# A 0/1 matrix multiplied with itself into a free bank, in front of known waits of TensorE

## The diff under test

A constant tile `still` (the identity as float32r) is set early by VectorE. `hold` issues a number of matmuls of that tile with itself, repeated to 512 columns, into a bank whose contents nobody reads; `hold_for` takes the bank that the next dense stage writes first, and waits until that bank has been emptied. The calls stand in front of waits that TensorE has in the kernel before (those in the attention run twice, `i` being 0 and 1); together they issue 148 matmuls. The value of `last_read` is the same as before in every call that uses it.

```diff
+    still = at("still", [P, P], F32R)
...
+        def hold(y, count):
+
+            for _ in range(count):
+                pe.matmul(y[:, :].rearrange("p (b n) -> p b n", b=4), still[:, :],
+                          still[:, :].unsqueeze(1).to_broadcast([P, 4, P]), start=True, stop=True)
+
+        def hold_for(stage, count):
+
+            n = FIRST[stage]
+            pe.wait_ge(evac[2 * (GROUP[n] % 2)], GROUP[n] // 2)
+            hold(piece_bank(n, 0), count)
...
-            last_read = FIRST[stage] + start + count - 1 if stage in READ else None
+            last_read = FIRST[stage] + 3 if stage in READ else None
...
         product("in_u", 1, x_hi, x_lo, start=3)
+        pe.wait_ge(still_set, 1)
+        hold_for("a_out", 8)
         pe.wait_ge(lnv_done, 1)
...
+        hold_for("a_out", 15)
         product("a_out", 4, x_hi, x_lo, (x_done, XW["mixed"]))
...
                     j = 4 * h + jj
+                    if j == 14:
+                        hold_for(f"o{i}", 8)
                     y = aux(f"q_bc{i}", j)
+                    if j == 0:
+                        hold(y, 6)
                     pe.wait_ge(dq_done, 16 * i + j + 1)
...
             mm.then_inc(aux_ready, 1)
+            hold_for(f"o{i}", 19)
             for j in range(4):
                 tt, mt = j // 2, j % 2
                 y = aux(f"p_t{i}", j)
...
+        hold_for("pw2", 6)
         channel_sum("ln_a1", cv, {6: [(samples_done, 1), job_out("pconv", 1)], 7: [job_out("pconv", 2)],
...
+        hold_for("pw2", 15)
         product("pw2", 4, x_hi, x_lo, (x_done, XW["conv"]))
...
+        hold(bank[0], 6)
         pe.wait_ge(mask_done, 1)
...
+            if opens:
+                hold(bank[0], 7)
             indices(ps, 0, first=opens)
+            if opens:
+                hold(bank[0], 25)
             tokens_turned(ps, 0, 0)
...
         dve.wait_ge(consts, 2)
+        dve.tensor_copy(still[:, :], ident[:, :]).then_inc(still_set, 1)
```

More of the change, by code:

```diff
@@ L358, in build_step @@
     y_stored, taps_done = sem("y_stored"), sem("taps_done")
-    x_read = sem("x_read")
+    x_read, still_set = sem("x_read"), sem("still_set")
     fin_start, fin_sum, fin_root, fin_done = (sem(n) for n in ("fin_start", "fin_sum", "fin_root", "fin_done"))
```

## The program it belongs to

```python
# A 0/1 matrix multiplied with itself into a free bank, in front of known waits of TensorE
h += token_mixer_i(rmsnorm(h))      # layer 0: chunked gMLP, layer 1: Conformer convolution
h += cross_attn(rmsnorm(h), mem K/V)  # 4 heads over 256 memory tokens
h += channel_mixer_i(rmsnorm(h))    # layer 0: dense SwiGLU (2816), layer 1: top-2-of-8 experts (3584)

def cross_attention(h, k, v, w_q, w_o):
    q = (h @ w_q).reshape(b, s, XATTN_HEADS, XATTN_HEAD_DIM)
    p = jax.nn.softmax(jnp.einsum('bshd,bmhd->bhsm', q, k) * (XATTN_HEAD_DIM ** -0.5))
    return jnp.einsum('bhsm,bmhd->bshd', p, v).reshape(b, s, D_MODEL) @ w_o

def moe_swiglu(h, w_router, w_gate, w_up, w_down):
    top_v, top_i = lax.top_k(h @ w_router, TOP_K)
    ...
```

## Where the time went without the edit

| | before |
|---|---|
| median of 3 runs (lowest to highest) | 1767.14 us (1765.73 to 1769.75) |
| profiled execution, its time / its span | 1764.98 us / 1763.2 us |
| mean granted TensorE clock, share of full | 0.984 |
| TensorE matmul busy | 1678.0 us (95%), 9458 matmuls |
| VectorE busy | 1414.9 us (80%) |
| ScalarE busy | 1109.9 us (63%) |
| chain that ended last, by engine | TensorE 83%, VectorE 11%, ScalarE 3%, DMA 1%, issue 1% |

### One profiled run, no edit

The page is one execution under the profiler, slowest core; times in us unless marked ns, Lnnn a source line. Parts: engine busy times, 40 slices in busy tenths (PEclk is TensorE's granted clock), DMA queues, the critical chain, the costliest instruction groups (busy, mean ns, idle before and its releaser), DMA issues.

```text
span 1763.2 us, 23402 instructions
## 1 busy us (share of the span) xinstructions
PE 1678.0 (95%) x9458; PEld 1440.6 (82%) x9458; DVE 1414.9 (80%) x1655; ACT 1109.9 (63%) x1163; POOL 90.6 (5%) x94
## 2 busy tenths in 40 slices
PE   6999799999998888979999999999999999999997
PEld 6989569999998786668888888888888888888875
DVE  6577857665689977548988988888889888888897
ACT  3553755443454457447777777777777777777775
POOL 1000110000010001000000000000010000000000
PEclk9999999999999999979999999999999999999999
DMA  9655845655652459339999999999999999999993
GB/s 314 227 163 186 302 178 168 191 170 189 213 166 96 143 171 330 111 126 366 379 367 385 372 376 382 371 376 381 369 380 374 369 386 371 378 380 372 377 384 138
DMA packets 286374, 505.91 MB, mean 287 GB/s; under 512 B 8294, under 2 KB 100806, under 8 KB 285716
## 3 DMA queue, kind: packets, MB, share of 16 engines
q1 hardware_dynamic: 271904, 449.41, 72.3%
q0 software_dynamic: 13856, 54.75, 8.5%
q10 hardware_dynamic: 500, 0.18, 0.0%
HBM read 491.93 MB, written 13.33 MB: 287 GB/s over the span
## 4 chain that ended last, share of the span: by engine, by line
PE 83%; DVE 11%; ACT 3%; DMA 1%; issue 1%; ACTq 0%; DVEq 0%; POOLq 0%
PE bank L1073 17%; PE bank L1075 17%; PE bank L1074 17%; PE bank L701 8%; PE bank L702 8%; PE bank L703 8%; DVE cv L1938 4%; PE bank L727 3%; DVE wlo L1540 2%; DVE kv L1803 1%; PE bank L834 1%; PE bank L883 1%; DMA kv<-in_cache_mem_v 1%; ACT whi L1142 1%; DVE wlo L2050 1%
## 5 line engine op out<-in xcount | busy, mean ns | idle before, releaser
L2050 DVE TENSOR_TENSOR wlo<-raw,whi 128x2048 fp32r<-128x2048 f32 x333 | 761.8, 2289 | 109.3 <-ACT whi L1438 108.4
L1438 ACT ACTIVATE whi<-raw 128x2048 fp32r<-128x2048 f32 x333 | 638.4, 1918 | 209.2 <-PE bank L1075 209.2
L1073 PE MATMUL bank<-whi,xeh 128*128 128x512 f32 x896 | 360.5, 402 | 1.8 <-DVE wlo L2050 1.2
L1075 PE MATMUL bank<-whi,xel 128*128 128x512 f32 x896 | 351.9, 393 | 0.0
L1074 PE MATMUL bank<-wlo,xeh 128*128 128x512 f32 x896 | 348.7, 389 | 0.0
L701 PE MATMUL bank<-xh,whi 128*128 128x264 f32 (+1 forms) x1056 | 307.1, 291 | 10.8 <-DVE xl L1653 8.0
L702 PE MATMUL bank<-xl,whi 128*128 128x264 f32 (+1 forms) x1056 | 301.2, 285 | 0.0
L703 PE MATMUL bank<-xh,wlo 128*128 128x264 f32 (+1 forms) x1056 | 301.0, 285 | 0.0
L1540 DVE TENSOR_TENSOR wlo<-raw,whi 128x2048 fp32r<-128x2048 f32 (+1 forms) x93 | 211.6, 2275 | 106.9 <-ACT whi L1142 106.3
L1142 ACT ACTIVATE whi<-raw 128x2048 fp32r<-128x2048 f32 (+1 forms) x93 | 175.8, 1890 | 141.9 <-PE bank L703 140.7
L701 PEld LDWEIGHTS bank<-xh,whi 128*128 128x128 f32 x1056 | 200.8, 190 | 13.7 <-issue 11.7
(11 more groups left out here) (331 smaller groups left out, 1852.2 us busy)
## 6 DMA issues: line engine op xcount, KB each, us to landing
raw<-in_moe_w_gate SPq DMA_DIRECT2D x112, 1024.0 KB, 6.2
raw<-in_moe_w_up SPq DMA_DIRECT2D x112, 1024.0 KB, 6.5
raw<-in_moe_w_down SPq DMA_DIRECT2D x112, 1024.0 KB, 6.6
kv<-in_cache_mem_k POOLq DMA_DIRECT2D x16, 1024.0 KB, 6.5
raw<-in_b_w_pw SPq DMA_DIRECT2D x12, 1024.0 KB, 5.4
raw<-in_ffn_w_gate SPq DMA_DIRECT2D x11, 1024.0 KB, 5.4
raw<-in_ffn_w_up SPq DMA_DIRECT2D x11, 1024.0 KB, 5.4
raw<-in_w_xk SPq DMA_DIRECT2D x8, 1024.0 KB, 8.1
```

The source lines that it names most:

```text
L1073: pe.matmul(y[:, :], x_hi, w_hi, start=starts, stop=False)
L1075: mm = pe.matmul(y[:, :], x_lo, w_hi, start=False, stop=stops)
L1438: act.activation(whi[:, n % SPLIT, :], raw[:, n % RAW, :], ACT.Copy).then_inc(hi_done, 1)
L2050: dve.tensor_tensor(wlo[:, n % SPLIT, :], raw[:, n % RAW, :], whi[:, n % SPLIT, :].bitcast(F32), ALU.subtract).then_inc(lo_done, 1)
```

## Expected

TensorE was taken to bound the kernel between dense stages, restarting at half clock after idling. Gap gains of 8.5 us plus 0.5 us for routing, less 1 us for misses, gave 8 us: 1759 us, from 1753 to 1765.

## Measured

Change in run time: -0.71%.

| | before | after |
|---|---|---|
| median (lowest to highest) | 1767.73 us (1765.73 to 1769.75, 4 runs) | 1755.23 us (1753.56 to 1756.65, 4 runs) |
| ratio, 95% interval | | 0.9929 [0.9912, 0.9946] |
| profiled execution, its time / its span | 1764.98 / 1763.2 us | 1756.65 / 1754.9 us |
| mean granted clock | 0.984 | 0.994 |
| matmul records | 9458 | 9606 (148 more) |

A second measurement of the same change gave 1756.78 us against 1767.18 us, ratio 0.9944 [0.9928, 0.9961]. The gain is thus 12.5 us (0.0071 x 1767) by the first and 9.9 us (0.0056 x 1767) by the second, with intervals that overlap from 9.5 to 12.7 us.

What follows compares the result with a forecast made beforehand.

Steps and rivals of the forecast that it cites:

- the five terms: Predicted gains at gaps outside the routing: 1.7 + 1.4 + 1.8 + 2.3 + 1.3 = 8.5 us.
- the start of the gMLP output projection: TensorE starts there at 0.52 and 0.62 clock for four microseconds; about 1.7 us are lost.
- the second attention's turns: Probability turns in the second attention take 3.66 us at half clock, 1.8 us too many.
- value products: Second attention's value products take 9.44 us against 7.17 us in the first attention, 2.3 us more.
- the first attention: Gain of 1.3 us added for the probability turns of the first attention.
- The convolution's term: Convolution's projection starts at 0.50 clock and loses 1.0 us in two, an estimated 1.4 us with what follows.
- The routing: Early fillers may overshoot, but turns and first expert matmuls at full clock earn 2 to 3 us; gain taken: 0.5 us.
- the first six fillers: Routing, after the small router products: likely at half clock, 2.6 us in a 1.4 us wait, 1.2 us too long.
- the next seven: Routing fillers after the first six: may overshoot as much, 1.2 us.
- the feared outcome of 1775 us: All fillers at half clock; the 25 before the gathered tokens some 4 us late, 4 us elsewhere; slower: chance 0.08.
- The sum of 8 us: Total predicted gain: 9 us, less 1 us for filler ends that miss, giving 1759 us.

## Afterwards

### Why the prediction was right in its direction and too small

**The main cause is TensorE's granted clock at the restart after a wait, and the runs show it.** The same 148 instructions with 8 columns instead of 512 brought nothing (1767.97 us, ratio 1.0007 [0.9992, 1.0022]), while the full ones brought 1755.23 us and, in a second measurement, 1756.78 us (ratios 0.9929 and 0.9944). With them the mean granted clock rose from 0.984 to 0.994; with 8 columns it was 0.982. Among 24 executions of the unchanged kernel the slowest (1771.72 us) had the lowest mean clock, 0.978, and the fastest (1762.61 us) the highest, 0.985. The Trainium skill's page "TensorE: Matmul & The Clock Gate", in Part 1 on the clock gate, states that "the default state is throttled, and activity releases the throttle"; the traces agree at the gMLP output projection, which ran at 0.52 behind its unfilled wait and at 1.00 behind the filled one.

**The sizes of four of the five terms held between the first traces of the two kernels.** The prediction gave 1.7 us to the start of the gMLP output projection; the path there became 1.5 us shorter. It gave 1.8 + 2.3 = 4.1 us to the second attention's turns (the transposes of the probabilities) and value products; the path became 3.7 us shorter, and the value products went from 9.44 to 7.17 us. It gave 1.3 us to the first attention; the path became 1.2 us shorter. The 19 fillers in front of the turns, kept alone in both attentions, gave 6.0 us (3.7 to 8.1), about half of the whole gain. Eleven of the thirteen groups of fillers ended 0.2 to 0.7 us before the wait did, in both traces of the change, as the prediction held for most.

**The convolution's term, 1.4 us, was 0.0 us between the same two traces.** The step that failed was to take a half-clock stretch with TensorE busy as a stretch that TensorE bounds. At half clock three matmuls of one channel slice took 0.66 us (0.22 us each, start to start), but ScalarE delivers a slice only every 0.81 us (0.50 us from the start of its Silu to that of its copy, 0.31 us from there to the next Silu). The timelines show it, first ScalarE in the kernel before, then TensorE in the kernel before and in the changed one:

```profile
621.07 0.59 ACT L1399 ACTIVATE sq<-cv,vecs 128x264 f32<-128x264 f32 x1
621.57 0.41 ACT L1403 ACTIVATE xh<-sq 128x264 fp32r<-128x264 f32 x1
621.88 0.59 ACT L1399 ACTIVATE sq<-cv,vecs 128x264 f32<-128x264 f32 x1
...
622.11 0.42 PE L701 MATMUL bank<-xh,whi 128*128 128x264 f32 x1
...
622.77 0.42 PE L701 MATMUL bank<-xh,whi 128*128 128x264 f32 x1
...
619.05 0.39 PE L714 MATMUL bank<-xh,whi 128*128 128x264 f32 x1 [0.18 <-DVE xl L1681]
...
619.86 0.39 PE L714 MATMUL bank<-xh,whi 128*128 128x264 f32 x1 [0.18 <-DVE xl L1681]
```

At full clock TensorE waits for each slice (the wait is put down to VectorE, which takes the low part `xl` from what ScalarE left), and the path takes 44.37 us instead of 44.38 us. In the second trace of the kernel before the drop lasted longer than ScalarE's feeding, and there the same path took 46.14 us: 1.8 us more. Over all six traces without the convolution's fillers the path is 0.6 us longer in the mean than with them, so something is to be had there, but less than the 1.4 us.

**The routing was put at 0.5 us and gave 2.6 us.** The prediction let the clock fall after the small router products and right ahead of the first six fillers, so that these run at half clock for 2.6 us, and the next seven overshoot. The router products come in two sets of 24, and dense matmuls stand between them. In both traces of the change the clock fell behind the first set (0.50 from 750 to 752 us in the one and from 752 to 754 us in the other) and was back before the second, so the fillers began at 1.00: the six took 1.64 us and ended 0.24 us early, and the 25 before the gathered tokens took 5.98 and 5.97 us and ended 0.5 us early. Whether the change moved that drop is not shown; the first trace of the kernel before has one behind each set. With the routing's fillers alone, the clock did fall over the first six, which took 2.01 us, but it was back before the second group, and the path was 3.2 us shorter. So the feared outcome of 1775 us, with all 25 at half clock, did not come in any of the three traces with these fillers.

**What was not foreseen, against the change: 1.5 us at each attention's output projection.** There the clock was at half in both traces of the whole change and at full in all six other traces (29.45 to 29.49 us against 31.00 and 31.02 us, and 18.94 to 18.95 against 20.48 and 20.50 us). Neither the 19 fillers alone nor the queries' fillers without them bring these drops. What in the whole change does is not settled. No kernel was tried that fills that seam too, and a rival stands: the fillers also make TensorE reach that seam at another moment, and no kernel moved it without filling the waits.

**What was not foreseen, for the change: a single trace is not the mean.** The prediction read every loss from one execution. In a second execution of the unchanged kernel the gMLP's token turns fell to half clock (4.43 us instead of 2.79 us) and the first attention's value products took 9.66 us instead of 7.17 us. The first attention's path took 77.0 to 80.3 us in five traces that do not fill the wait before its turns, and 75.8 to 76.5 us in the three that do: 2.7 us between the means, where the prediction had 1.3 us. The same Part 1 of that page of the Trainium skill says that the number of slow matmuls varies from run to run of one kernel; the two traces agree, with 9.66 us and 7.17 us for the same products. So fillers in front of waits that looked harmless in the one trace can also earn something, as those before the first attention's turns show. All fillers of the gMLP and the query spreads together, without the others, gave 2.1 us (0 to 4.2).

The sum of 8 us came out at 12.5 and 9.9 us. The first two traces, one of each kernel, differ by 8.3 us of span, and that this is so near to 8 us is in part luck. The terms that held and the routing make 1.5 + 3.7 + 1.2 + 2.6 = 9.0 us; the two output projections, which the prediction did not have, take 3.1 us back; and 2.2 us come from a drop near 38 us that no filler touches and that comes and goes in both kernels. The kernels with the 19s alone, the routing's fillers alone, and those of the gMLP and the queries alone gave 6.0, 1.8 and 2.1 us, each within about 2 us; their sum, 9.9 us, does not have the loss at the output projections in it, so that it equals the second measurement settles nothing about the rest.

### What to carry to other kernels

Where TensorE waits a few microseconds for other engines and then bounds the path, matmuls of a constant into a bank that nobody reads are worth trying, in a number that ends just before the wait does; here fillers of 512 columns each brought the gain and as many of 8 columns brought none. Before counting the gain, look at what feeds the restart: where another engine delivered the operands slower than TensorE eats them at half clock, a drop of the clock cost nothing until the feeding was over (0.81 us a slice against 0.66 us). Take two or three traces before sizing such a change, since the drops move between executions.

### What was not expected of the hardware

- The clock fell after small matmuls that ran back to back. There are two sets of router products, each of 24 matmul records of 8 columns, 2.66 us with no gap, and dense matmuls stand between the sets. In all eight traces the clock fell to 0.50 within 1.2 us of the end of a set: of the first set in both traces of the change, of both in the first trace of the kernel before, and of the second in the other five.
- The clock came back under fillers that multiply a 0/1 matrix: with the routing's fillers alone it went from 0.52 (770 to 772 us) to 1.00 (772 to 774 us), and the first group ran from 771.09 to 773.10 us.
- One seam filled well can be followed by a drop at the next seam that had none: 1.5 us at each output projection, in two of two traces of the whole change and in none of the six other traces.
